# The last output projection as seven products over the two halves of the pooled branch, pooling groups in the order 2, 4, 8, 16

**Trace summary.** How to read it: one execution, slowest core, us unless ns; L and a number is a source line. 1 busy time by engine, 2 the same in 40 slices (tenths; PEclk the granted TensorE clock), 3 DMA queues, 4 the chain that set the end, 5 groups by cost and what they waited for, 6 DMA issues and landing times.

```text
span 1890.7 us, 25969 instructions
## 1 busy us (share of the span) xinstructions
PE 1877.7 (99%) x9298; PEld 1589.8 (84%) x9298; DVE 1000.3 (53%) x1489; ACT 899.3 (48%) x1737; POOL 1043.7 (55%) x1265
## 2 busy tenths in 40 slices
PE   9999999999999999999999999999999999999998
PEld 7878888898888988888889888888878888998887
DVE  2531321431123398777737864876546748854652
ACT  5522443532333454455555544276646756653332
POOL 5732644453465498878854753166524364565572
PEclk9999999999999999999999999999999999999999
DMA  6341533232233432233242331569522244733331
GB/s 238 103 110 43 136 84 89 73 87 75 78 106 106 146 100 90 90 111 109 74 146 62 105 96 45 134 173 273 127 62 68 95 140 121 192 102 94 95 117 50
DMA packets 112626, 205.52 MB, mean 109 GB/s; under 512 B 11612, under 2 KB 17352, under 8 KB 112510
## 3 DMA queue, kind: packets, MB, share of 16 engines
q1 hardware_dynamic: 97684, 176.70, 31.0%
q0 software_dynamic: 6912, 12.59, 4.1%
q10 hardware_dynamic: 7914, 14.69, 2.3%
HBM read 195.80 MB, written 8.12 MB: 108 GB/s over the span
## 4 chain that ended last, share of the span: by engine, by line
PE 96%; DVE 2%; ACT 1%; DMA 0%; issue 0%; POOL 0%; DVEq 0%; SPq 0%; ACTq 0%; POOLq 0%
PE proj L2664 22%; PE proj L2666 21%; PE proj L2665 21%; PE work L3100 2%; PE work L3102 2%; PE work L3101 2%; PE proj L2822 2%; PE proj L2821 2%; PE proj L2823 2%; PE proj L2815 1%; PE proj L2817 1%; PE proj L2818 1%; PE work L3262 1%; PE work L2666 1%; PE work L2665 1%; PE work L2664 1%
## 5 line engine op out<-in xcount | busy, mean ns | idle before, releaser
L788 POOL TENSOR_TENSOR w_lo<-w_raw,w_hi 128x256 fp32r<-128x256 f32 x1008 | 821.4, 850 | 684.5 <-ACT w_hi L862 683.9
L862 ACT CAST w_hi<-w_raw 128x512 fp32r<-128x512 f32 x552 | 326.4, 619 | 402.1 <-PE proj L2666 309.0
L2664 PE MATMUL proj<-act_hi,w_hi 128*128 128x512 f32 (+1 forms) x1184 | 446.9, 377 | 0.6 <-DVE arena L1970 0.3
L2666 PE MATMUL proj<-act_hi,w_lo 128*128 128x512 f32 (+1 forms) x1184 | 440.7, 372 | 0.0
L2665 PE MATMUL proj<-act_lo,w_hi 128*128 128x512 f32 (+1 forms) x1184 | 440.5, 372 | 0.0
L2664 PEld LDWEIGHTS proj<-act_hi,w_hi 128*128 128x128 f32 x1184 | 223.1, 188 | 40.2 <-issue 0.7
L2665 PEld LDWEIGHTS proj<-act_lo,w_hi 128*128 128x128 f32 x1184 | 223.1, 188 | 39.1 <-issue 0.7
L2666 PEld LDWEIGHTS proj<-act_hi,w_lo 128*128 128x128 f32 x1184 | 222.9, 188 | 39.2
L2664 PE MATMUL proj<-w_hi,act_hi 128*128 128x512 f32 x512 | 203.8, 398 | 0.1
L788 POOL TENSOR_TENSOR w_lo<-arena,w_hi 128x256 fp32r<-128x256 f32 x188 | 174.6, 962 | 48.6 <-ACT w_hi L862 48.5
L2666 PE MATMUL proj<-w_hi,act_lo 128*128 128x512 f32 x512 | 200.1, 391 | 0.0
(11 more groups left out here) (436 smaller groups left out, 3259.1 us busy)
## 6 DMA issues: line engine op xcount, KB each, us to landing
w_raw<-in_w_in SPq DMA_DIRECT2D x154, 256.0 KB, 2.7
w_raw<-in_w_in_ab SPq DMA_DIRECT2D x130, 256.0 KB, 2.8
w_raw<-in_w_mlp SPq DMA_DIRECT2D x72, 256.0 KB, 2.9
arena<-in_w_mlp SPq DMA_DIRECT2D x28, 512.0 KB, 4.0
w_raw<-in_w_in_c SPq DMA_DIRECT2D x56, 256.0 KB, 2.9
arena<-in_w_in_ab SPq DMA_DIRECT2D x32, 256.0 KB, 4.3
w_raw<-in_w_out_ab SPq DMA_DIRECT2D x32, 256.0 KB, 2.6
w_raw<-in_w_out_c SPq DMA_DIRECT2D x32, 256.0 KB, 2.7
```

Source lines behind the costliest of these rows:

```text
L788: ins = pool.tensor_tensor(w_lo[:, slot, c], raw_of(b)[:, c], w_hi[:, slot, c].bitcast(F32), ALU.subtract)
L862: act.copy(w_hi[:, b % RING, :], raw_of(b)).then_inc(hi_ready, 1)
L2664: pe.matmul(out_, a_hi, b_hi, start=first, stop=False, skip_group_check=by_part)
L2666: return pe.matmul(out_, a_lo, b_hi, start=False, stop=last, skip_group_check=by_part)
```

**Timings so far.**

| what | value |
|---|---|
| measured time, median of three | 1892.08 us |
| span of the profiled execution | 1890.7 us |
| TensorE matmul busy | 1877.7 us (99%), 9298 matmuls |
| VectorE busy | 1000.3 us (53%) |
| ScalarE busy | 899.3 us (48%) |
| GpSimd busy | 1043.7 us (55%) |
| chain that ended last | TensorE 96%, VectorE 2%, ScalarE 1% |

**Task.**

```python
def odd_layer(x, pre_g, post_g, w_in, pool_w, pool_scale, w_out):   # x: 512 x 1024
    h = rmsnorm_2(x, pre_g)
    u = h @ w_in                               # 1024 x 4096
    p, z = u[..., :C_WIDTH], u[..., C_WIDTH:]  # C_WIDTH = 2048
    pooled = multiscale_pool(p)                # 4 groups of 512: mean of the last 2, 4, 8, 16 tokens, minus the token
    mixed = einsum('bsgc,gce->bsge', pooled, pool_w)   # 512 x 512 in each group
    mixed = mixed.reshape(B, S, C_WIDTH) * pool_scale
    y = (mixed * silu(z)) @ w_out              # 512 x 2048 times 2048 x 1024: the last projection
    return x + rmsnorm_2(y, post_g)
```

**Change tried.** The 2048 input features of the last projection are taken as two halves (pooling groups 0 and 1, groups 2 and 3), the 512 tokens as two halves of 256, and the 1024 output columns as two halves of 512. Seven products of 256 x 1024 by 1024 x 512 replace eight. Their left sides are quarters of `odd_z`, or signed sums of them (S1 to S4, made by VectorE at double width, 1024 elements a partition). Their weights are quarters of `w_out`, or sums: eight blocks each for T3, T1 and T4 are summed on VectorE, those of T2 by an accumulating DMA that GpSimd issues. The rests (w_lo) of T2 and T4 are made by VectorE, those of the other five products by GpSimd. T3 takes the place before the last mixing slab. The order of the pooling groups, named by POOL_ORDER, is 0, 1, 2, 3, as it was. The diff below is cut to its core; what is left out are offsets, counters, waits of the DMA queue, and the squares and roots of the end.

```diff
@@ -135,6 +134,17 @@
     def block(self, p, k):
 
         return self.first + 2 * p + k
+
+
+W_T3, W_B11, W_T1, W_T2, W_B21, W_B22, W_T4 = range(7)
+POOL_ORDER = (0, 1, 2, 3)
+
+
+class Wide(Slab):
+
+    def __init__(self, part, sources):
+        super().__init__("odd_out", sources, 0)
+        self.part = part
 
 
 def plan_slabs(W):
...
@@ -218,18 +228,22 @@
     def pool_mix(g):
         slab("pool_mix", W["pool_w_2"], 0, row=g * NCOL, rows=NCOL)
 
-    pool_in(0)
+    def out_quarter(i, k):
+        return [W["w_out_c_2"][POOL_ORDER[2 * i + j // 4] * NCOL + (j % 4) * P:POOL_ORDER[2 * i + j // 4] * NCOL + (j % 4 + 1) * P,
+                               k * NCOL:(k + 1) * NCOL] for j in range(KD)]
+
+    pool_in(POOL_ORDER[0])
     for i in range(2):
         slabs.append(Seven("odd_z", w_c, C_WIDTH + i * D))
-    for g in range(1, len(POOL_WINDOWS)):
-        pool_in(g)
-        pool_mix(g - 1)
-    slab("odd_out0", W["w_out_c_2"], 0, banks=0)
-    pool_mix(len(POOL_WINDOWS) - 1)
-    slab("odd_out0", W["w_out_c_2"], NCOL, banks=0)
-    slab("odd_out1", W["w_out_c_2"], 0, row=D, banks=0)
-    slabs[-1].own_end = True
-    slab("odd_out1", W["w_out_c_2"], NCOL, row=D)
+    for at in range(1, len(POOL_ORDER)):
+        pool_in(POOL_ORDER[at])
+        pool_mix(POOL_ORDER[at - 1])
+    q11, q12, q21, q22 = [out_quarter(i, k) for i in range(2) for k in range(2)]
+    slabs.append(Wide(W_T3, q22))
+    pool_mix(POOL_ORDER[-1])
+    for part, sources in ((W_B11, q11), (W_T1, KD * [None]), (W_T2, KD * [None]), (W_B21, q21), (W_B22, q22), (W_T4, KD * [None])):
+        slabs.append(Wide(part, sources))
+    slabs[-1].kept, slabs[-1].summed = q12, q22
 
     first = bank0 = used0 = events = 0
     filled = [0] * 4
...
+        elif isinstance(s, Wide):
+            used0 += s.n - 1
         else:
-            used0 += max(s.n - 1, 0) if s.banks or s.own_end else s.n
+            used0 += max(s.n - 1, 0) if s.banks else s.n
     return slabs
 
 
@@ -273,6 +289,24 @@
             loads.append(("added", 0, 8 * downs + 2 * summed + k + 1) if summed is not None else
                          ("own", slot, 16 * (downs + 1)))
             downs += j == s.n - 1
+            continue
+        if isinstance(s, Wide):
+            maker = "seven" if s.part in (W_T2, W_T4) else "plain"
+            made[maker] += 1
+            lo_at.append((maker, made[maker]))
+            added = 8 * (downs + group)
+            if s.part in (W_T1, W_T2, W_T4):
+                place.append(("wide", j))
+                loads.append({W_T1: ("added", 0, added + KD + j + 1), W_T2: ("wide_sum", j, 16 * (group + 1)),
+                              W_T4: ("added", 0, added + 2 * KD + j + 1)}[s.part])
+                continue
+            slot = ring % RING
+            slots[slot] += 16
+            ring += 1
+            place.append(("ring", slot))
+            if s.part == W_T3:
+                t3_loads[len(loads)] = slots[slot]
+            loads.append(("added", 0, added + j + 1) if s.part == W_T3 else ("ring", slot, slots[slot]))
...
+        def wide_tiles(half, k):
+
+            g = POOL_ORDER[2 * half + k]
+            return odd_z[:, 4 * g:4 * g + 4, :]
+
+        def a_part(i, j, k):
+
+            return wide_tiles(j, k)[:, :, 2 * P * i:2 * P * (i + 1)]
+
+        S3, S1, S2, S4 = range(4)
+        WIDE_SUMMED = {(S3, 0): 1, (S3, 1): 2, (S2, 0): 3, (S1, 0): 4, (S2, 1): 5, (S1, 1): 6, (S4, 0): 7, (S4, 1): 8}
+        WIDE_S_AT = {S3: 1, S1: 1, S2: 0, S4: 1}
+
+        def wide_sum_of(n, k):
+
+            return a_part(*{S3: (1, 0), S2: (1, 0), S1: (0, 0), S4: (0, 1)}[n], k)
+
+        def wide_slot(half, k):
+
+            at = slice(4 * k, 4 * k + 4), slice(2 * P * half, 2 * P * (half + 1))
+            return act_hi[:, at[0], at[1]], act_lo[:, at[0], at[1]]
...
+            plain_rests(odd_sevens[-1].first + odd_sevens[-1].n, wide[W_T1].first)
+            t1, t2 = wide[W_T1], wide[W_T2]
+            for j in range(KD):
+                pool.wait_ge(hi_ready, t1.first + j + 1)
+                rest(t1.first + j).then_inc(lo_ready, 1)
+                wait_lo(pool, t1.first + j)
+                pool.dma_start(wide_kept[j], wide[-1].summed[j], accum_op=ALU.add).then_inc((kept_summed + ring_summed)[j], 16)
+            for part in (W_B21, W_B22):
+                for j in range(KD):
+                    pool.wait_ge(hi_ready, wide[part].first + j + 1)
+                    rest(wide[part].first + j).then_inc(lo_ready, 1)
...
+            act.wait_ge(proj_full, by_name["pool_mix"][2].end)
+            for n in range(4):
+                mixed_hi(n)
+            prepare(wide[W_B11].first + 2)
+            wide_hi(S1, 0)
+            prepare(wide[W_B11].first + 4)
+            act.wait_ge(proj_full, mix3.end)
+            for n in range(4, KD):
+                mixed_hi(n)
+            prepare(wide[W_T1].first)
+            wide_hi(S1, 1)
+            prepare(wide[W_T1].first + 7)
+            for m in range(2):
+                act.wait_ge(out_full, 2 * W_B11 + m + 1)
+                act.wait_ge(proj_free, mix3.bank0 + 2 + m + 1)
+                act.copy(proj[:, 2 + m, :], work[:, m, :]).then_inc(b_seeded, 1)
+            for k in range(2):
+                wide_hi(S2, k)
+            prepare(wide[W_T2].first + 7)
+            act.wait_ge(pool_done, 4 * len(POOL_ORDER))
+            for m in range(2):
+                act.wait_ge(out_full, 2 * W_T1 + m + 1)
+                act.copy(out_right[:, m, :], proj[:, m, :]).then_inc(own_copied, 1)
+            for k in range(2):
+                wide_hi(S4, k)
...
+            def wide_sum(n, k):
+                if n == S3:
+                    vec.wait_ge(proj_free, by_name["pool_mix"][k].end)
+                    out_ = vec.tensor_tensor(a_part(1, 0, k), a_part(0, 0, k), a_part(1, 0, k), ALU.subtract)
+                else:
+                    first, second, summed, others = {
+                        S2: (a_part(1, 0, k), a_part(1, 1, k), a_part(1, 0, k), LEFT_OUT + 2),
+                        S1: (a_part(1, 0, k), a_part(0, 0, k), a_part(0, 0, k), LEFT_OUT + WIDE_SUMMED[S2, k]),
+                        S4: (a_part(1, 0, k), a_part(0, 1, k), a_part(0, 1, k), LEFT_OUT + WIDE_SUMMED[S2, k])}[n]
+                    vec.wait_ge(left_summed, others)
+                    if n == S2:
+                        vec.wait_ge(proj_free, by_name["pool_mix"][2 + k].end)
+                        vec.wait_ge(left_ready, LEFT_OUT + 2)
+                    elif n == S1:
+                        vec.wait_ge(act_ready, ACT_AT["mixa"] + 2)
+                    else:
+                        vec.wait_ge(aux_ready, AUX_AT["mixb"] + 4 * k + 4)
+                    out_ = vec.scalar_tensor_tensor(summed, first, -1.0, second, ALU.mult, ALU.subtract)
+                out_.then_inc(left_summed, 1)
+
+            WIDE_ORDER = {S3: 0, S1: 2, S2: 4, S4: 6}
+
+            def wide_lo(n, k):
+                vec.wait_ge(left_hi_ready, LEFT_OUT + WIDE_ORDER[n] + k + 1)
+                hi, lo = wide_slot(WIDE_S_AT[n], k)
+                vec.tensor_tensor(lo, wide_sum_of(n, k), hi.bitcast(F32), ALU.subtract).then_inc(left_ready, 1)
+
+            def first_lo(k):
+                vec.wait_ge(act_hi_ready, ACT_AT["mixa"] + k + 1)
+                hi, lo = wide_slot(0, k)
+                vec.tensor_tensor(lo, a_part(0, 0, k), hi.bitcast(F32), ALU.subtract).then_inc(act_ready, 1)
+
+            def mixed_lo(n):
+                vec.wait_ge(aux_hi_ready, AUX_AT["mixb"] + n + 1)
+                hi, lo = aux(n)
+                vec.tensor_tensor(lo, wide_tiles(1, n // 4)[:, n % 4, :], hi.bitcast(F32), ALU.subtract).then_inc(aux_ready, 1)
+
+            def t3_added(j):
+                b = wide[W_T3].first + j
+                vec.wait_ge(raw_loaded[place[b][1]], t3_loads[b])
+                vec.tensor_tensor(raw_of(b), raw_of(b), wide_kept[j], ALU.add).then_inc(block_added, 1)
+
+            def t1_added(j):
+                wait_raw(vec, wide[W_B11].first + j)
+                vec.wait_ge(block_added, WIDE_ADDED + j + 1)
+                vec.tensor_tensor(wide_kept[j], wide_kept[j], raw_of(wide[W_B11].first + j), ALU.add).then_inc(block_added, 1)
+
+            def t4_added(j):
+                wait_raw(vec, wide[W_B21].first + j)
+                wait_lo(vec, wide[W_T2].first + j)
+                vec.tensor_tensor(wide_kept[j], wide_kept[j], raw_of(wide[W_B21].first + j), ALU.add).then_inc(block_added, 1)
+
+            def wide_rest(b):
+                vec.wait_ge(hi_ready, b + 1)
+                vec.tensor_tensor(w_lo[:, b % RING, :], raw_of(b), w_hi[:, b % RING, :].bitcast(F32), ALU.subtract)\
+                   .then_inc(seven_lo_ready, 1)
+
+            for at, s in enumerate(by_name["pool_in"]):
+                g = POOL_ORDER[at]
+                w, last = POOL_WINDOWS[g], at + 1 == len(POOL_ORDER)
+                if last:
+                    for k in range(2):
+                        wide_sum(S3, k)
```

(198 more changed lines are left out.)

128 lines of the change are left out of this document (75 added, 53 removed).

**Effect.** The kernel now needs 1.5% more time.

The changed kernel took 1920.48 us (median of four runs, 1919.4 to 1922.43), the kernel before 1892.07 us beside it: a ratio of 1.0149, 95% interval 1.0136 to 1.0161. It is 28 us slower; the forecast was 1887.3 us. The profiled execution has a span of 1918.2 us.

The account below looks back on a forecast made before the run. The prediction took TensorE to bound the kernel around the last projection. From 1892.1 us it took 10.8 us for saved matmuls and added 6 us of waits: 1887.3 us, between 1881.0 and 1896.0.

Parts of the forecast that it names:

- the 6 us of waits: TensorE waits about 6 us in all: before the third product, in its middle, and slightly in the fourth.
- The saving: Around the last projection, 336 matmuls replace 384; 48 fewer at 0.224 us remove 10.8 us, all on the path.
- GpSimd's two half-block rests: Two halves of 0.820 us, 1.64 us a block, against 1.34 us on TensorE.
- the eight-slot ring: Ring of eight weight blocks; with two products given to VectorE, it should cover GpSimd's 1.64 against TensorE's 1.34 us.
- the list that the forecast added up to 74 us: VectorE's work from last pooling input slab's end to fourth product's last weight rest: 74 us against 65 us of TensorE.
- The wait at the third product: TensorE waits before the third product, its sum coming behind eight weight sums, and in its middle; part of 6 us.
- The strongest way to the other side: Contention slows VectorE and GpSimd by a quarter in the dense stretch; waits become 18 us, kernel 1899 us.
- The chance of 0.14 for slower: Chance that the whole kernel becomes slower by over 0.2%: 0.14.

**Why the prediction was wrong.**

The forecast took 10.8 us off for the matmuls saved and put 6 us back for waits of TensorE: 1887.3 us. The term that failed is the 6 us of waits. Measured from the first matmul of the first product (T3), the end of the kernel would take 93 us free of waits, took 103.6 us before and 131.2 us after. So the waits, and the clock that they cost, came to 38 us.

**The saving was right.** The forecast took 48 matmuls at a spacing of 0.224 us, 10.8 us less. With the waits all but removed (the orders of ScalarE and of the pooling groups changed, T2's accumulating DMAs left out, GpSimd's rests cut to a quarter) a product of 48 matmuls took 10.9 us, the least that any run showed, and seven such products are 103.6 - 93 = 10.6 us shorter than the four slabs. The whole kernel took 1884.7 us there, 7.9 us under the kernel before beside it, with 3 us of waits left.

**The main cause: GpSimd's weight rests, slowed by VectorE's operations as these are by them, did not keep up with TensorE.** A block of weights used to feed twelve matmuls (2.7 us), now six (1.36 us). The forecast took 1.64 us for GpSimd's two half-block rests and said that the eight-slot ring and the two products given to VectorE would cover the difference. But 1.64 us was a mean over different cases, and the trace of the kernel before has them apart: beside a pooling VectorE four halves took 4.17 us (2.1 us a block), with VectorE idle two halves took 1.44 us. In the same way a 128x16 operation of VectorE took 0.17 us in one pooling chunk and 0.59 us in the next:

```profile
1800.42 4.17 POOL L788 TENSOR_TENSOR w_lo<-w_raw,w_hi 128x256 fp32r<-128x256 f32 x4 [1.81 <-ACT w_hi L862]
1847.85 1.44 POOL L788 TENSOR_TENSOR w_lo<-w_raw,w_hi 128x256 fp32r<-128x256 f32 x2 [1.28 <-ACT w_hi L862]
...
1757.48 0.17 DVE L2649 TENSOR_TENSOR arena<-arena,edges 128x16 f32<-128x16 f32 x1
1762.10 0.59 DVE L2649 TENSOR_TENSOR arena<-arena,edges 128x16 f32<-128x16 f32 x1
```

In the new form the slow case is the rule. GpSimd's block took 2.3 to 2.4 us beside VectorE and 1.4 us alone. VectorE's 128x512 operations with two inputs in SBUF took 1.15 to 1.22 us beside GpSimd and 0.68 us without it, so that the list that the forecast added up to 74 us took 96.5 us, 7.5 us of it idle. Cutting the rests to a quarter of their columns, with nothing else changed, gave back 18.0 us of the 38 us; on top of the other three changes it gave back 1903.8 - 1884.7 = 19.1 us. No other single change gave more than 10.1 us, and three others together gave 16.7 us: this is the largest part of the loss, and not all of it. The mis-sized terms are thus GpSimd's block, 1.64 against 2.3 us, and VectorE's list, 74 against 96.5 us. That the slowing, and not GpSimd's own pace, makes nearly all of its lateness is worked out from these rows (alone, 1.4 us a block is close to TensorE's 1.36) and was not tried by itself: no run took VectorE's work away and left the rests whole.

The Trainium skill, page "SBUF — State Buffer", section "SBUF: two separate sides", says that VectorE and GpSimd share a port pair under an exclusive lock that is held for a whole instruction, also against a VectorE operation with two SBUF inputs when GpSimd's reads SBUF. The rows agree that the two take turns: VectorE's operations started every 1.14 us while a GpSimd block of two halves took 2.3 us, one each in turn; operations with one input in a bank stayed at 0.68 us beside a busy GpSimd; and VectorE's sums, cut from 512 to 64 columns, still took 0.71 us each beside the first product's rests, where such a sum took 0.21 us alone. They don't agree that the whole of both instructions is kept apart: alone VectorE's operations started every 0.60 us and GpSimd's halves every 0.70 us, 1.30 us for the pair, and the pair took 1.14 us in turn.

**A cause that the forecast did not have: ScalarE's program order.** It looked at VectorE and GpSimd, and left ScalarE out. The roundings of T3's last four weight blocks, of the last mixing slab's blocks and of the second product's (B11) third and fourth stood in ScalarE's queue behind roundings that waited 10.49, 4.77 and 14.67 us for VectorE. TensorE waited 6.5 us, 7.4 us and 2.2 us there. Changing that order alone gave back 5.0 us, shortening VectorE's last pooling group alone (groups in the order 3, 2, 1, 0) 10.1 us. Both together, with the accumulating DMAs left out, made T3 and the mixing slab free of waits, 19.2 us less in those two; but B11 and the third product (T1) took no less, and the kernel gained 16.7 us. A single change moved part of the wait to the next late maker.

**The wait at the third product was seen, and put down to the wrong thing.** The forecast had TensorE waiting before and in the middle of the third product for its input sum, and slightly in the fourth, 6 us in all. In the trace every one of the third product's waits ends with a rest of GpSimd, 2.6 us a block: 1.71 us of rests and 0.9 us for a DMA issue and the wait before it. Left out altogether the DMAs gave only 2.3 us, since the rests then took 2.3 us a block beside VectorE; moved behind the eight rests they cost 5.3 us.

**The clock was not in the sum.** The granted clock was 1.00 in this stretch before, and 0.83, 0.75 and 0.91 in three stretches of 20 us after. It stood at its lower level (1.2 GHz, granted 0.50) from 1799 to 1803 us, behind TensorE's wait of 6.5 us, and from 1811 to 1818 us, at the end of the wait of 7.4 us and behind it. The mixing slab had no wait inside it and took 13.6 us instead of 10.9; the second half of T3 took 7.9 us for 24 matmuls instead of 5.4. That is some 5 of the 38 us in these two places, and it followed from the waits: with the waits gone the clock was 1.00 again.

**The strongest way to the other side had the right mechanism and the wrong price.** It said that contention would make both engines a quarter slower, for 1899 us. Beside each other GpSimd's block took 1.6 times and VectorE's operation 1.7 times its time alone, and the late roundings and the clock came on top: 1920 us. The quarter was less than the rows that it named gave (0.69 to over 1.0 us). The chance of 0.14 for slower was small for a forecast whose own list had VectorE at 74 us against 65 us of TensorE.

What stays open: how the 18 us that short rests give are shared between GpSimd's own work and the slowing; and whether another assignment of the rests to engines would pay. Neither was tried. With the rests short and ScalarE's order and VectorE's pooling as they were, 2.3 and 6.3 us of the waits at T3 and the mixing slab stayed.

**What to carry to other kernels.**

When a matrix form saves matmuls by using each weight block on fewer banks, compare what every helper engine spends on a block with the new, shorter time that TensorE gives it, and take the helpers' durations from rows in which the other helper is busy, not from their means. Where several engines feed one in a chain, a repair of one link moves part of the wait to the next, as a 14.5 us gain at the first product ended as 5.0 us of the kernel. In an in-order queue, put the operations that the bounding engine needs soon ahead of those that wait for a slower engine.

**What the runs showed of the hardware that was not expected.**

An operation of VectorE with both inputs in SBUF took 0.68 us alone and 1.14 us from start to start beside GpSimd, one operation of each in turn; GpSimd's block of two halves went from 1.4 to 2.3 us by the same. A short operation lost about as much as a long one: a sum of 64 columns took 0.21 us alone and 0.71 us beside the rests, while operations of 512 columns started every 0.60 us alone and every 1.14 us beside them. Beside rests with DMA issues between them VectorE's operations took up to 2.70 us, one per GpSimd block of 2.61 us; when the DMAs were left out they took 1.2 us. Why a DMA issue holds VectorE so much longer no run here shows. TensorE's granted clock fell in or after waits of 6.5 and 7.4 us and cost some 5 us in the two stages that followed, while with many waits of about 1 us each (1850 to 1870 us) it stood at 1.00.
